# Scores against the compressed keys: both groups in one zero-padded key tile, one product of 32 columns in place of two of 15

## The edit

The key tile grows from 16 to 32 columns and moves into `stat`. It is zeroed, and group 0's keys go into rows 0 to 63, columns 0 to 14, group 1's into rows 64 to 127, columns 16 to 30, by two copies of ScalarE. One product over 128 rows then gives both groups' scores. They land in one PSUM bank, not two.

```diff
-          17: ((("Sc", 0), 4), (("Sc", 1), 5)),
+          17: ((("Sc",), 4),),
...
-    kcmpT = take(16)
+    kcmpT = stat[:, 176:208]
...
-                out_ = [begin(("Sc", g)) for g in range(2)]
+                ps = begin(("Sc",))
                 for tb in range(TB):
                     for r in range(4):
-                        c = (tb * 4 + r) * 16
-                        for g in range(2):
-                            rows = slice(g * HD, (g + 1) * HD)
-                            last = nc.tensor.matmul(out_[g][:, c:c + N_CMP], pairT[rows, PAIR_QN + r, tokens(tb)],
-                                                    kcmpT[rows, 0:N_CMP], start=True, stop=True,
-                                                    skip_group_check=True)
-                            if tb == 1 and r == 3:
-                                end(last, ("Sc", g))
-                        if IDLE_BETWEEN and not (tb == 1 and r == 3):
+                        c = (tb * 4 + r) * 32
+                        last = nc.tensor.matmul(ps[:, c:c + 32], pairT[:, PAIR_QN + r, tokens(tb)], kcmpT,
+                                                start=True, stop=True, skip_group_check=True)
+                        if tb == 1 and r == 3:
+                            end(last, ("Sc",))
+                        else:
                             idle(banks[PLAN[("PT", *UNITS1[16])][0]])
...
-                    free(nc.scalar.copy(kcmpT[:, 0:N_CMP], ps[:, 0:N_CMP]), ("kcmp",))
+                    for g in range(2):
+                        ins = nc.scalar.copy(kcmpT[g * HD:(g + 1) * HD, g * 16:g * 16 + N_CMP],
+                                             ps[g * HD:(g + 1) * HD, 0:N_CMP])
+                    free(ins, ("kcmp",))
...
+            link(nc.vector.memset(kcmpT, 0.0))
...
+                ps = wait_full(dve, ("Sc",))
                 for g in range(2):
-                    ps = wait_full(dve, ("Sc", g))
                     for tb in range(TB):
                         hs = slice(tb * HEADS + 4 * g, tb * HEADS + 4 * g + 4)
-                        ins = tt(sv[:, hs, :],
-                                 ps[:, tb * 64:(tb + 1) * 64].rearrange("p (h n) -> p h n", h=4)[:, :, 0:N_CMP],
+                        pairs = ps[:, tb * P:(tb + 1) * P].rearrange("p (r n) -> p r n", r=4)
+                        ins = tt(sv[:, hs, :], pairs[:, :, g * 16:g * 16 + N_CMP],
                                  per_block("cmpadd")[:, tb, :].unsqueeze(1).to_broadcast([P, 4, N_CMP]), ALU.add)
-                    free(ins, ("Sc", g))
-                    wait_read(dve, ("Sc", g))
+                free(ins, ("Sc",))
+                wait_read(dve, ("Sc",))
```

More of the change, by code:

```diff
@@ L288 @@
           13: ((("cmp", 0), 4),), 14: ((("cmp", 1), 5),), 16: ((("kcmp",), 4), (("vblk",), 5)),
-          17: ((("Sc", 0), 4), (("Sc", 1), 5)), 20: ((("pcT",), 6),), 21: ((("Oc", 0), 7), (("Oc", 1), 6)),
+          17: ((("Sc",), 4),), 20: ((("pcT",), 6),), 21: ((("Oc", 0), 7), (("Oc", 1), 6)),
           24: ((("memT", 0), 0), (("memT", 1), 1)), 25: ((("memT", 2), 6), (("memT", 3), 7))}
@@ L355, in build @@
         gain_rows_in = sb("gain_rows_in", [D])
-        stat = sb("stat", [176])
+        stat = sb("stat", [208])
         ada_at = nc.sbuf_base
@@ L417, in build @@
         hbias = take(2)
-        kcmpT = take(16)
+        take(16)
         vblk = take(HEADS, HD)
```

## The computation

```python
k_cmp = compress(kc, pe_k, w1k, w2k)                 # B, n_cmp = 15, G = 2, dh = 64
s_c = jnp.einsum('bgrtd,bngd->bgrtn', q_t, k_cmp) * scale
p_c = masked_softmax(s_c, mask_c)
o_cmp = jnp.einsum('bgrtn,bngd->bgrtd', p_c, v_cmp)
```

## Baseline

| | |
|---|---|
| timed runs before | 1292.69 us median of 3 (1289.08 to 1298.84) |
| profiled execution | 1303.26 us, span 1301.4 us |
| TensorE busy | 1145.7 us, 88% of the span |
| mean granted TensorE clock | 0.948 |
| chain that ended last | PE 48%, DMA 31%, DVE 12% |
| 32 score matmuls (L1078) | first starts at 165.1 us, last at 169.4 us |

### Profiler output for the unedited kernel

How to read it: one execution, slowest core, us unless ns; L and a number is a source line. 1 busy time by engine, 2 the same in 40 slices (tenths; PEclk the granted TensorE clock), 3 DMA queues, 4 the chain that set the end, 5 groups by cost and what they waited for, 6 DMA issues and landing times.

```text
span 1301.4 us, 14284 instructions
## 1 busy us (share of the span) xinstructions
PE 1145.7 (88%) x4963; PEld 750.6 (58%) x4963; DVE 854.9 (66%) x1829; ACT 484.6 (37%) x1060; POOL 555.0 (43%) x479
## 2 busy tenths in 40 slices
PE   6889999989999989999979798787978879878777
PEld 3667777789988878976744353343533435323333
DVE  6776745655464178775589777767677676776554
ACT  3373322555544467574423223212222122221312
POOL 1457331556677546431434334333343333434330
PEclk8899957999999999999989999898998999898999
DMA  9543321545467443334499999999999999999995
GB/s 383 213 151 130 146 114 65 194 167 187 165 225 274 173 170 134 126 143 198 137 417 401 422 422 421 420 422 422 421 421 422 421 421 421 422 421 422 422 422 239
DMA packets 53608, 381.18 MB, mean 293 GB/s; under 512 B 6176, under 2 KB 6560, under 8 KB 7712
## 3 DMA queue, kind: packets, MB, share of 16 engines
q0 software_dynamic: 36864, 268.45, 49.7%
q1 hardware_dynamic: 15808, 111.00, 22.9%
q10 hardware_dynamic: 864, 0.82, 0.2%
HBM read 379.20 MB, written 1.05 MB: 292 GB/s over the span
## 4 chain that ended last, share of the span: by engine, by line
PE 48%; DMA 31%; DVE 12%; ACT 3%; issue 3%; POOL 1%; PEldq 1%; PEld 0%; SPq 0%; DVEq 0%; ACTq 0%
PE bank L822 16%; DMA arena<-uv_dram,arena 13%; PE bank L1618 11%; DMA ring<-uv_dram,arena 9%; PE bank L786 7%; PE row_bank L822 6%; DMA mix_rows<-uv_dram,arena 4%; DMA memT<-uv_dram,arena 3%; PE row_bank L786 3%; DVE gain_rows_in L3101 2%; DVE arena L2428 1%; DMA ada<-uv_dram,arena 1%; PE bank L1553 1%; POOL v_lo L2210 1%; PE bank L911 1%
## 5 line engine op out<-in xcount | busy, mean ns | idle before, releaser
L2210 POOL TENSOR_TENSOR v_lo<-ring,d_hi 128x512 fp32r<-128x512 f32 x189 | 269.5, 1440 | 293.5 <-ACT d_hi L1713 226.2
L1618 PE MATMUL bank<-arena 128*128 128x512 f32 x532 | 258.2, 623 | 42.6 <-ACT arena L2132 42.6
L2200 POOL DMA_INDIRECT arena<-uv_dram,arena x133 | 126.9, 954 | 204.9 <-PE bank L1618 151.4
L1618 PEld LDWEIGHTS bank<-arena 128*128 128x128 f32 x532 | 103.9, 199 | 179.9 <-issue 120.9
L1618 PE MATMUL bank<-ring,arena 128*128 128x512 f32 x284 | 146.4, 651 | 48.5 <-ACT arena L2132 48.5
L1713 ACT CAST d_hi<-ring 128x512 fp32r<-128x512 f32 x200 | 120.9, 620 | 138.4 <-PE bank L822 81.1
L2290 DVE TENSOR_TENSOR v_lo<-ring,d_hi 128x512 fp32r<-128x512 f32 x63 | 60.0, 952 | 124.0 <-ACT d_hi L1713 117.9
L2124 ACT ACTIVATE arena<-arena 128x4 f32<-128x4 f32 (+1 forms) x70 | 14.4, 205 | 320.3 <-DVE gain_rows_in L3101 305.2
L1618 PEld LDWEIGHTS bank<-ring,arena 128*128 128x128 f32 x284 | 57.3, 208 | 127.1 <-issue 65.7
L2132 ACT ACTIVATE arena<-ident,arena 128x128 f32<-128x128 f32 x256 | 82.3, 390 | 101.9 <-DVE arena L3108 101.4
L2200 POOL DMA_INDIRECT ring<-uv_dram,arena x71 | 66.7, 939 | 121.7 <-PE bank L1618 115.3
(11 more groups left out here) (448 smaller groups left out, 2399.8 us busy)
## 6 DMA issues: line engine op xcount, KB each, us to landing
ring<-w_dram SPq DMA_DIRECT2D x87, 1024.0 KB, 4.8
arena<-w_dram SPq DMA_DIRECT2D x14, 1024.0 KB, 10.0
arena<-uv_dram,arena POOLq DMA_INDIRECT x133, 22.8
ring<-uv_dram,arena POOLq DMA_INDIRECT x71, 21.9
x<-x_dram SPq DMA_DIRECT2D x1, 1024.0 KB, 5.6
arena<-mem_dram SPq DMA_DIRECT2D x1, 1024.0 KB, 17.1
memT<-w_dram SPq DMA_DIRECT2D x1, 1024.0 KB, 9.0
arena<-const_dram SPq DMA_DIRECT2D x1, 868.0 KB, 17.7
```

What stands on the lines that cost most here:

```text
L1618: last = nc.tensor.matmul(acc[tb, c][:, :], diag[:, s % N_DIAG, :], expert_rows(s)[:, D + c * 512:D + (c + 1) * 512], start=False, stop=(s ...
L2200: nc.gpsimd.indirect_dma_start(expert_rows(s), None, uv_in, bass.IndirectOffsetOnAxis(ap=ids[:, s:s + 1], axis=0)).then_inc(s_got[ROW_PLAC ...
L2210: nc.gpsimd.tensor_tensor(v_lo[:, r, :], dense_quarter(d, r), d_hi[:, r, :], ALU.subtract).then_inc(s_dpl, 1)
```

## A guess before measuring

TensorE was taken as the bound around the change. From 1292.7 us, 2 us for shorter score steps and 13 us for the kept clock came off, giving 1278; the prediction was 1280 us, range 1272 to 1293.

## On the chip

New time over old: 0.9879, so faster.

The changed kernel takes 1279.95 us (median of 4 runs, 1273.09 to 1280.69), the kernel before 1293.34 us (4 runs, 1289.08 to 1298.84): ratio 0.9879, 95% interval 0.984 to 0.9919, so 1.2% faster. The predicted 1280 us was hit, but only a part of the gain comes from the reason given for it: the larger part comes from a line of the change that the prediction passed over. A ratio here is worked out from the runs of both kernels and is not the quotient of the two medians. The runs of the kernel before lie in two groups (of 25 runs in one session, 11 from 1288 to 1295 us and 14 from 1298 to 1305 us), and its median jumps with the group that holds the middle run.

What follows compares the result with a forecast made beforehand.

Steps and rivals of the forecast that it cites:

- 13 us from the clock: Units behind the scores: with TensorE's clock kept at full, 32 us shrink to about 19, a gain of 13.
- the case that some runs do not lose it: Scores and after: if some timed runs of before did not lose the clock, 2 to 9 us of gain are left.
- The step of the scores: Score steps on TensorE: 0.28 us each in place of 0.54; eight cost about 2.2 us, not 4.3, saving 2.
- The clock survives the scores: Scores: TensorE's clock stays up through them, as in the equally dense compression, instead of falling some 3 us in.
- The other side: Behind the scores: clock falls in a later stretch or stays low beyond 32 us; costs 4 us, giving 1295.

## Looking back

### Why the time was forecast right, for a cause that was mostly another

**The main cause: 128 bytes.** The change puts the padded key tile into `stat`, which grows from 176 to 208 floats a partition, and so moves all later tiles by 128 bytes, most buffers of the expert rows among them. The rows then arrive at 427 GB/s in place of 421, while the DMA engines are full, and the stage that fetches them, half of the kernel, takes 650 us in place of 659. Shown from both sides: with the longer `stat` alone and nothing else changed, the kernel before took 1283.24 us against 1298.8 (ratio 0.9918, 427 GB/s); with all of the new products and the tiles back at their old addresses, 1289.13 us (0.9955, 421 GB/s). A shift of 256 bytes gave 421 GB/s and no gain (0.9991). In the eight profiled kernels the stage took 649.7 to 650.9 us with this shift and 658.7 to 659.9 us without it, so some 9 us of the 13.4 us between the two medians are the addresses. The intervals of the two ratios (a gain of 0.47 to 1.18% and of 0.14 to 0.77%) overlap; it is the length of the stage that makes this the larger part. The longer `stat` is part of the change, and the prediction had no term for it. Why addresses 128 bytes apart give another rate is open.

**The term that failed: 13 us from the clock.** The prediction read one profile, in which TensorE's clock fell to half in the scores and stayed there for over 30 us, and took the whole of that loss off the median of the timed runs. It did name the case that some runs do not lose it, with 2 to 9 us left, but its 1280 us rests on the full loss. The mechanism is real. In that profile the units behind the scores took 34.1 us (169.73 to 203.78), and 19.0 us (165.63 to 184.59) in the profile after, where the clock held. But the loss varies from run to run: a profile with the same score code (the 256-byte shift) had its clock back at full about 7 us after the fall. Its span is 14.0 us shorter than that of the kernel before, and 13.1 us of this lie between the first score product and the output projection (49.5 us against 62.6). What decides whether the clock comes back early is open. The timed runs fit this: of 25 runs of the kernel before, the 7 below 1291 us had a mean granted clock of 0.954 to 0.960, the 14 above 1298 us one of 0.940 to 0.954. The profiled execution was one of the long ones, 1303.26 us against a median of 1293, so its loss is not that of the median run. Products and clock together are worth 0.45% (0.14 to 0.77%) by the ratio of the kernel with the new products and the old addresses, 5.8 us of 1293 and not 15. The 10 runs of that kernel lie between 1287.3 and 1290.8 us, at the low end of the kernel before: what the new products take away is mostly its long runs. So the total of 1280 us came out right by luck: the shift of addresses, not forecast, made up what the clock did not give.

**The step of the scores.** Expected at 0.28 us in place of 0.54, from the compression steps of the same shape: right, it is 0.25. Eight steps save 2.7 us in the two profiles, of which part is the fallen clock in the last steps of before. Wide rows without fewer products gained nothing that can be told: 16 products over 128 rows, at the shifted addresses, had a ratio of 0.9937, the shift alone one of 0.9918. How the 5.8 us divide between shorter steps and clock is not settled. Four idle products in place of one between the old score steps, which kept the clock in their profile and cost 2.3 us of their own, also left no long runs: 1286.9 to 1291.4 us in 10 runs, beside 19 of the kernel before that reached 1303.7. But their ratio of 0.9975 has an interval that ends at 1.0005, so this only points to the clock.

**The clock survives the scores.** Right in kind. In the four profiled kernels with score steps of 0.48 or 0.54 us and one idle product, the clock fell inside the scores; in the four with shorter steps, or with four idle products in each, it fell after them. The Trainium skill, "TensorE: Matmul & The Clock Gate", section "What's actually happening", says that the throttled state is the default and that activity lifts it. The traces agree in part: in the kernel before the granted clock was 1.00 from 144 to 165 us, where idle products alternate with few short records, and 0.51 from 168 us on, after the thinner score steps. But from 174 to 184 us the clock was 0.51 with the new products at the old addresses and 1.00 in the profile after the change, though TensorE was busy for 7.81 of the 8 us ahead of this in both. So its busy time in that stretch does not tell the two apart.

**The other side** (the clock falling in a later stretch instead) did occur, without turning the sign, and it is where a part of the clock's gain is given back. In two of the three profiles with eight products (the one without idle products between them, and the one at the old addresses) the clock fell near 175 us, for some 10 us. Chain of waits at the old addresses:

```profile
172.39 1.60 PE row_bank L788 x6
...
178.86 2.49 PE row_bank L788 x6
...
184.50 1.48 PE row_bank L788 x6
...
193.44 1.50 PE row_bank L788 x6
```

The four units from 172.39 to 193.44 us take 21.1 us here, and 16.4 us (172.27 to 188.64) in the profile after the change, where the clock held: 4.7 us are given back. In that profile the clock fell near 191 us, in the unit in which it had fallen near 210 us in the kernel before, so that fall is not new.

**A wait that gives nothing back.** In the last unit of this attention stage ScalarE's exponentials wait for VectorE, which is held by the weighing of rows that stand ahead in its order. Timelines, in brackets the idle time before and its releaser; first the new products at the old addresses, then the kernel before:

```profile
193.21 3.51 DVE L2342 SCALAR_TENSOR_TENSOR arena<-ring,arena 128x512 f32<-128x512 f32 x2
...
200.07 0.37 ACT L1728 ACTIVATE arena<-row_bank,stat 128x128 f32<-128x128 f32 x1 [5.44 <-issue]
```

```profile
207.61 3.51 DVE L2339 SCALAR_TENSOR_TENSOR arena<-ring,arena 128x512 f32<-128x512 f32 x2
...
214.47 0.37 ACT L1729 ACTIVATE arena<-row_bank,stat 128x128 f32<-128x128 f32 x1 [5.43 <-issue]
```

The wait is as long in both, 6.86 us from the weighing to the exponentials, although TensorE runs at full clock in the first and, from 209 us on, at half in the second. So it takes nothing from the change; a clock that falls just there does not make the exponentials later.

### What to carry to other kernels

A change that lengthens a tile also moves everything allocated behind it. Run the kernel before with that resize alone before crediting the arithmetic, above all when a long stage with full DMA engines follows. And a loss seen in one profiled execution is a term of the median only if the spread of the timed runs says so: a profile 10 us above the median is a sample of the long runs, and what it shows is likely more than the median run loses. A right total is no evidence for its terms.

### What the runs showed of the hardware that was not expected

- Expert rows of 8 KB per partition (268 MB in the run) arrive, between 800 and 1200 us, at 421 GB/s in the four kernels with `stat` at 176 or 240 floats and at 427 in the four with 208. So addresses 128 bytes apart differ by 1.4%, 256 bytes apart not at all. The cause inside the chip was not looked for. The Trainium skill, "SBUF — State Buffer", section "SBUF: two separate sides", puts the DMA side's peak at about 436 GB/s; by that figure, as an estimate, the two rates are 97% and 98% of it.
- An idle product behind products over 64 rows takes 0.21 us on the chain, the same one behind products over 128 rows 0.11 to 0.12 us, at full clock in both cases.
- Dropping the idle products between the short score steps made no difference that can be told from chance (1278.25 us against 1279.95, in two sessions): the 16 records alone took 1.71 us in place of 1.9 with the seven idle products, and the clock was still at full behind them.
